# Group norm's logarithm and exponential after the next round's token copy, with key sums and the A and B products placed later

## What was changed

No operation is added, removed or resized; numbers that place the operations in their engines' queues differ.

- Group norm's Ln and Exp (ScalarE) go from plan times 17.0 and 17.1 to 21.0 and 21.6, which are 1.0 and 1.6 of the round after, behind the token copy at 0.5. Their consumers `d` and `e` (VectorE) go from 18.3 to 24.9, and `y` (GpSimd) from 18.8 to 27.5. The last unit of each pass keeps nearly its old places.
- The RMS norms' Ln goes from 16.9 to 0.95 of a round, and the scaling that follows them to 5.3 of that same round.
- `E` and `Ei` of the next unit (ScalarE) go from 0.05 and 0.1, ahead of the token copy, to 1.62 and 1.64.
- The key sums `ss` (TensorE) go from 11.9 to 13.2, and their three readers on VectorE from 13.91 to 14.5.
- `A`, `T` and `B` (VectorE) go from 14.55, 15.72 and 15.74 to 16.9, 17.2 and 17.9. The last additions of the solve stand at 15.45 and 15.75, the variance and centring at 16.5 and 16.6, the `WT` copies (ScalarE) at 17.4 and 17.7.
- The attention's last product on GpSimd goes from 5 to 9 behind its denominators.

```diff
@@ -282,7 +282,7 @@
     return 20.6 + 2.8 * c
 
 
-LN_AT = 16.9
+LN_AT = 0.95
 OPEN = [round(0.3 + 0.66 * q, 2) for q in range(30)]
 SPARE = [z for q, z in enumerate(OPEN) if q % 6 != 3]
 FREE = [3.35, 5.25, 5.9, 7.5, 9.4, 10.6, 12.5, 16.8, 18.9, 19.5]
@@ -303,7 +303,7 @@
 
 def quiet(z):
 
-    return min(t for t in STARTS if t > z) + 5.3 if -20.0 <= z < T_END else z + 0.9
+    return round_of(z) + 5.3 if -20.0 <= z < T_END else z + 0.9
 
 
 def open_places():
@@ -972,7 +972,7 @@
             ins.then_inc(S["pe_pr"].up((g, "rk" if part == 0 else "vg")), 1)
             if u.sample or (u.last and u.p != PS):
                 spent(w, "pe_pr", (g, "rk" if part == 0 else "vg"))
-        yield 11.9
+        yield 13.2
         E.wait_ge(S["dve_pr"], (g, "gs"))
         E.wait_ge(S["act_pr"], (g, "kk2"))
         E.wait_ge(S["dve_pr"], (g, "rkk"))
@@ -1509,7 +1509,7 @@
             elif u.last and u.p == NP - 1:
                 ins = cpa(K.pcarry[:, 8 * ct + j:8 * ct + j + 1], src[:, 255:256])
             ins.then_inc(up((g, nm)), 1)
-        yield 0.05
+        yield 1.62
         E.wait_ge(S["dve_pr"], (g, "S"))
         if u.sample:
             eo = K.EBs[:, :, 1:9]
@@ -1524,7 +1524,7 @@
                 E.wait_ge(S["dve_pr"], (g - 1, "A"))
                 E.wait_ge(S["pool_pr"], (g - 1, "R"))
         act(eo, src, AF.Exp, scale=-C0).then_inc(up((g, "E")), 1)
-        yield 0.1
+        yield 1.64
         E.wait_ge(S["act_pr"], (g, "E"))
         act(K.s[:, N], K.s[:, N], AF.Exp, scale=C0, bias=K.lnhalf[:, 0:1]).then_inc(up((g, "Ei")), 1)
         yield 3.4
@@ -1565,10 +1565,10 @@
         if g >= 1:
             E.wait_ge(S["dve_po"], (g - 1, "d"))
         act(K.m2[:, N], O[:, N], AF.Square, scale=1.0 / 64).then_inc(up((g, "m2")), 1)
-        yield 17.0
+        yield 17.9 if g in LAST else 21.0
         E.wait_ge(S["dve_po"], (g, "var"))
         act(K.m2[:, N], K.m2[:, N], AF.Ln, bias=GN_EPS).then_inc(up((g, "ln")), 1)
-        yield 17.1
+        yield 17.95 if g in LAST else 21.6
         E.wait_ge(S["act_po"], (g, "ln"))
         act(K.m2[:, N], K.m2[:, N], AF.Exp, scale=-0.5).then_inc(up((g, "rs")), 1)
 
@@ -2004,20 +2004,20 @@
         gs = K.gs[g % 3][:, N]
         E.wait_ge(S["act_pr"], (g, "tg"))
         stt(gs, gs, 1.0, P[:, 256:256 + n], ALU.add, ALU.mult).then_inc(up((g, "gs")), 1)
-        yield 13.91
+        yield 14.5
         E.wait_ge(S["pe_pr"], (g, "ss"))
         ts(K.kn[:, 0:n // 64], P[:, 256:256 + n // 64], 1e-12, ALU.add).then_inc(up((g, "kn")), 1)
-        yield 13.93
+        yield 14.51
         E.wait_ge(S["pool_pr"], (g, "V"))
         stt(vt[:, N], P[:, 0:n], 0.25, vt[:, N], ALU.mult, ALU.mult).then_inc(up((g, "t8")), 1)
-        yield 13.94
+        yield 14.52
         E.wait_ge(S["dve_pr"], (g, "kn"))
         if g >= 3:
             E.wait_ge(S["dve_sc"], (g - 3, "end"))
             if K.units[g - 3].sample:
                 E.wait_ge(S["act_sc"], (g - 3, "u2"))
         E.rcp(K.kn2[u.tri][:, 0:n // 64], K.kn[:, 0:n // 64]).then_inc(up((g, "kn2")), 1)
-        yield 14.55
+        yield 16.9
         if g >= 1:
             E.wait_ge(S["pe_sc"], (g - 1, "s2", 0))
         if u.sample:
@@ -2027,13 +2027,13 @@
         f3 = lambda z: z.rearrange("p (b t) -> p b t", t=b3)
         E.wait_ge(S["act_pr"], (g, "E"))
         stt(f3(K.AR[:, 0, N]), f3(K.k[:, N]), K.nkk[:, j:j + 1], ex, ALU.mult, ALU.mult).then_inc(up((g, "A")), 1)
-        yield 15.72
+        yield 17.2
         E.wait_ge(S["act_pr"], (g, "ta"))
         E.wait_ge(S["pool_pr"], (g, "t7"))
         if g >= 1:
             E.wait_ge(S["dve_pr"], (g - 1, "B"))
         stt(K.ta[:, N], K.ta[:, N], 1.0, K.k[:, N], ALU.add, ALU.mult).then_inc(up((g, "T")), 1)
-        yield 15.74
+        yield 17.9
         E.wait_ge(S["act_pr"], (g, "Ei"))
         E.wait_ge(S["dve_pr"], (g, "T"))
         stt(K.BTt[:, N], K.ta[:, N], vcol(V_KK, j), K.s[:, N], ALU.mult, ALU.mult).then_inc(up((g, "B")), 1)
@@ -2138,11 +2138,11 @@
         stt(K.m2[:, N], O[:, 256:256 + n], 1.0 / 64, K.m2[:, N], ALU.mult, ALU.subtract).then_inc(up((g, "var")), 1)
         yield 16.6
         stt(K.ot[g % 2][:, N], O[:, N], -1.0 / 64, K.ot[g % 2][:, N], ALU.mult, ALU.add).then_inc(up((g, "c")), 1)
-        yield 18.3
+        yield 18.9 if g in LAST else 24.9
         E.wait_ge(S["act_po"], (g, "rs"))
         E.wait_ge(S["dve_po"], (g, "c"))
         stt(K.ot[g % 2][:, N], K.ot[g % 2][:, N], K.hv[:, 16 + j:17 + j], K.m2[:, N], ALU.mult, ALU.mult).then_inc(up((g, "d")), 1)
-        yield 18.35
+        yield 18.95 if g in LAST else 24.95
         E.wait_ge(S["dve_po"], (g, "d"))
         E.wait_ge(S["dve_pr"], (g, "t8"))
         stt(K.ot[g % 2][:, N], K.ot[g % 2][:, N], K.hv[:, 24 + j:25 + j], K.v[g % 3][:, N], ALU.add, ALU.add).then_inc(up((g, "e")), 1)
@@ -2256,7 +2256,7 @@
         p, h, x = key[1:]
         if x[0] != "o":
             return
-        yield max(PLAN.end(key) + 0.15 + 0.45, den_at(p, h) + 5.0)
+        yield max(PLAN.end(key) + 0.15 + 0.45, den_at(p, h) + 9.0)
         dv = int(x[1])
         E.wait_ge(S["dve_mm"], (p, h, x))
         E.wait_ge(S["rdi"], K.mo[p, h])
@@ -2425,7 +2425,7 @@
         if g >= 1:
             E.wait_ge(S["pe_po"], (g - 1, "mv"))
         cp(K.ob[:, N], K.ot[g % 2][:, N]).then_inc(up((g, "ob")), 1)
-        yield 18.8
+        yield 19.4 if g in LAST else 27.5
         E.wait_ge(S["dve_po"], (g, "e"))
         E.wait_ge(S["dve_pr"], (g, "gs"))
         dst = K.yRS[:, j, :] if u.sample else K.yR[u.p % 2][:, j, 256 * u.blk:256 * u.blk + 256]
```

## The computation

```python
def _rmsnorm(x, g):
    return x * lax.rsqrt(jnp.mean(x * x, axis=-1, keepdims=True) + NORM_EPS) * g

def _wkv_step(S, inp):
    r, w, k, v, kk, a = inp
    sa = jnp.einsum('bhvk,bhk->bhv', S, kk)
    S = S * w[:, :, None, :] - sa[..., None] * (kk * a)[:, :, None, :] + v[..., None] * k[:, :, None, :]
    return S, jnp.einsum('bhvk,bhk->bhv', S, r)

def _rwkv7(...):
    ps = pf + mu * (prev - pf)
    r, k, v, wd, ad = jnp.split(ps, ...)
    w_log = -jax.nn.softplus(-(w0 + jnp.tanh(wd) @ w_up)) - 0.5
    decay = jnp.exp(-jnp.exp(w_log))
    a = jax.nn.sigmoid(a0 + ad @ a_up)
    kk = k * k_k
    kk = kk * lax.rsqrt(jnp.sum(kk * kk, axis=-1, keepdims=True) + 1e-12)   # the key sums
    k = k * (1.0 + (a - 1.0) * k_a)
    s_final, o = lax.scan(_wkv_step, wkv_state, (r, decay, k, v, kk, a))
    mean = jnp.mean(o, axis=-1, keepdims=True)                               # group norm
    var = jnp.mean(jnp.square(o - mean), axis=-1, keepdims=True)
    o = (o - mean) * lax.rsqrt(var + GN_EPS) * ln_g + ln_b
    return o + jnp.sum(r * k * r_k, axis=-1, keepdims=True) * v
```

## Baseline

| what | value |
|---|---|
| profiled execution, its own time | 2335.83 us |
| its slowest core (6), span | 2334.8 us; the eight cores 2302.2 to 2334.8 us, granted clock 0.923 to 0.935 |
| TensorE busy | 1801.8 us (77%) |
| VectorE, ScalarE, GpSimd busy | 1428.5 us (61%), 1219.9 us (52%), 861.1 us (37%) |
| chain that ended last | PE 44%, ACT 20%, DVE 16%, issue 11%, DMA 7%, POOL 2% |
| table loads on ScalarE | 147, 188.6 us, 1283 ns each |
| one group norm (timeline from 1024.23 us): Ln, Exp | 0.42 us, 0.41 us |
| one preparation (timeline from 1027.42 us): `E`, `Ei` | 0.45 us, 0.51 us |
| one round boundary on VectorE (from 1019.94 us): `A`, `T`, `B`; variance, centring; a stage's addition | 0.45, 1.44, 0.50 us; 0.41, 0.41 us; 0.28 us |

### One profiled run, no edit

One profiled execution on the slowest core, in us unless ns is written; L12 is line 12 of the kernel. 1 busy time (PEld: TensorE's weight loads), 2 busy tenths in 40 slices (PEclk: granted clock), 3 DMA queues, 4 the chain that ended last, 5 costly groups with the idle time before them and its releaser, 6 DMA issues.

```text
span 2334.8 us, 57309 instructions; the slowest of 8 cores (2302.2 to 2334.8 us)
## 1 busy us (share of the span) xinstructions
PE 1801.8 (77%) x21771; PEld 1074.2 (46%) x21771; DVE 1428.5 (61%) x3959; ACT 1219.9 (52%) x3031; POOL 861.1 (37%) x1755
## 2 busy tenths in 40 slices
PE   2886787778888876788788775778887787788886
PEld 1564444664444453444444442444444455445544
DVE  2665675555677654666676564656677666566655
ACT  2454555675555545555555544554554555555552
POOL 1442344443344422333444322243344243344432
PEclk9998898779999997999999997989999799899997
DMA  7477356994555556544564654445545345544453
GB/s 163 61 123 145 55 69 101 143 152 75 92 91 83 92 91 111 79 83 70 85 105 63 108 97 94 68 70 92 89 72 96 79 75 97 91 84 77 84 106 95
DMA packets 100038, 216.21 MB, mean 93 GB/s; under 512 B 43161, under 2 KB 45362, under 8 KB 99734
## 3 DMA queue, kind: packets, MB, share of 16 engines
q0 software_dynamic: 50336, 168.05, 45.7%
q1 hardware_dynamic: 49430, 44.49, 7.9%
HBM read 364.69 MB, written 15.86 MB: 163 GB/s over the span
## 4 chain that ended last, share of the span: by engine, by line
PE 44%; ACT 20%; DVE 16%; issue 11%; DMA 7%; POOL 2%; SPq 0%; DVEq 0%; ACTq 0%; POOLq 0%
PE ps L189 37%; ACT L198 6%; PE ps L192 3%; PE ps L195 3%; ACT s_m L198 2%; DVE s_dense L215 2%; DMA s_xt<-xall 2%; ACT s_dense L198 2%; DMA y<-s_xt 2%; ACT s_mb L198 1%; DVE s_M L215 1%; DVE s_xt L215 1%; ACT s_XZY L201 1%; ACT s_w L198 1%; DVE s_XZY L212 1%
## 5 line engine op out<-in xcount | busy, mean ns | idle before, releaser
L189 PE MATMUL ps<-s_xnT,s_ring 128*128 128x256 bf16 (+1 forms) x4384 | 934.2, 347 | 66.7 <-DVE s_dense L215 33.7
L189 PEld LDWEIGHTS ps<-s_xnT,s_ring 128*128 128x128 bf16 x4384 | 392.1, 102 | 276.2 <-issue 75.3
L201 ACT CAST s_XZY<-ps 128x256 bf16<-128x256 f32 (+2 forms) x816 | 258.1, 354 | 395.6 <-PE ps L189 384.0
L231 POOL DMA_DIRECT2D s_ring<-wall x288 | 167.9, 584 | 433.1 <-PE ps L189 411.5
L212 DVE TENSOR_TENSOR s_XZY<-ps,s_XZY 128x128 bf16<-128x128 f32 (+1 forms) x672 | 176.7, 281 | 119.4 <-ACT s_XZY L201 107.9
L189 PEld LDWEIGHTS ps<-s_XZY 64*64 64x64 bf16 x5792 | 148.5, 110 | 163.9 <-issue 68.2
L189 PE MATMUL ps<-s_XZY 64*64 64x64 bf16 (+1 forms) x5792 | 206.5, 206 | 21.7 <-DVE s_XZY L212 13.1
L198 ACT ACT_TABLE_LOAD x147 | 188.6, 1283 | 27.3 <-DVE s_maskS L227 24.7
L198 ACT ACTIVATE s_dense<-ps 128x512 f32<-128x512 f32 (+3 forms) x208 | 117.5, 567 | 150.7 <-PE ps L189 149.1
L215 DVE SCALAR_TENSOR_TENSOR s_dense<-s_dense,ps 128x512 f32<-128x512 f32 (+1 forms) x168 | 109.8, 654 | 131.4 <-ACT s_dense L198 79.8
L198 ACT ACTIVATE s_mb<-ps,s_vecs 128x256 f32<-128x256 f32 (+1 forms) x216 | 102.6, 476 | 72.1 <-PE ps L189 68.9
(11 more groups left out here) (254 smaller groups left out, 4088.0 us busy)
## 6 DMA issues: line engine op xcount, KB each, us to landing
s_ring<-wall POOLq DMA_DIRECT2D x288, 512.0 KB, 6.4
s_xt<-xall SPq DMA_DIRECT2D x34, 512.0 KB, 8.3
y<-s_xt SPq DMA_DIRECT2D x17, 512.0 KB, 4.5
s_R<-ck POOLq DMA_DIRECT2D x16, 512.0 KB, 9.6
s_R<-cv POOLq DMA_DIRECT2D x8, 512.0 KB, 11.6
s_dense<-cv POOLq DMA_DIRECT2D x8, 512.0 KB, 9.8
s_dense<-rdd SPq DMA_DIRECT2D x16, 256.0 KB, 5.3
s_R<-swkv SPq DMA_DIRECT2D x16, 256.0 KB, 9.9
```

Source lines behind the costliest of these rows:

```text
L189: return self.put(self.e.matmul(out, lhsT, rhs, start=start, stop=stop))
L201: return self.put(self.e.copy(out=out, in_=in_))
L231: return self.e.dma_start(out=out, in_=in_)
```

## Timing with the edit

Run time went up by 0.71%.

The changed kernel took 2345.94 us (median; 2329.76 us for the kernel before in the same measurement): a ratio of 1.0071, interval 1.0048 to 1.0094. It is 0.7% slower, where 2.7% faster had been forecast. Ratios leave out executions in which one die ran at a lower clock than the other, such as those of 2410.22 us before and 2458.47 us after.

The account below looks back on a forecast made before the run. The prediction took TensorE's waits at the round boundary, behind the last WT copy and the key sums' gate, as what the change acts on: 2331 - 95 - 25 + 55 = 2266 us; it predicted 2268 us, range 2225 to 2325 us.

Parts of the forecast that it names:

- The gain at the `WT` copies: At the round boundary, the solve's transposes queue behind the last WT copy: 80 to 110 of TensorE's 110.1 us come back.
- The key sums: At the gate ahead of the key sums, TensorE waits 46.3 us: about 25 us of it come back.
- The price behind the token copy: Behind ScalarE's token copy, 4.35 us of work enter a 3.41 us gap; first-stage copies come 0.6 to 1.2 us late: 40 to 70 us.
- The strongest way to the other side: Token-copy gap delays the solve's first stage 2 us and more, B holds the transposes: 2360 us; no separate chance given.

## Review

### Why the prediction was wrong

The forecast was 2268 us with a range of 2225 to 2325 us, and the change was measured at a ratio of 1.0071, 2345.94 us. The main cause: the change made two holds, places where an operation stands in an in-order queue ahead of a short one on which TensorE waits. One is on VectorE, where group norm's scaling `d` and addition `e` stand ahead of the update of the state matrix M0; the other is on ScalarE, where the tanh into `ta` stands ahead of the `WT` copies and now has to wait for a late `B`. Undoing either one took more off the time than the whole 0.7%. With `d` and `e` alone moved from 4.9 to 3.8 of a round, the changed kernel took 0.9840 of the time before; with the tanh into `ta` alone moved behind the `WT` copies it took 0.9886; with that move and `d` and `e` behind the M0 update, 0.9773.

- **Group norm's consumers were left out of the sum.** This is the step that failed first. The forecast counted what Ln and Exp leave and where they go, and never asked where `d` and `e` land on VectorE. They land between `k` and the M0 update of the state chain. TensorE's wait for that update rose from 35.2 to 107.7 us. Moved only behind the update, `d` and `e` held the next scaling of `U` instead (56.4 to 111.4 us) and the gain was 25 us; moved to 3.8 of a round, where VectorE waits for ScalarE anyway, they gave 0.9840 / 1.0071 = 0.977, 2.3%.
- **The gain at the `WT` copies.** Of TensorE's 110.1 us of waiting for them, 80 to 110 us were to come back; 58 us did. The forecast took the transposes' start to be set by VectorE's `A`, `T` and `B`; it did not see that ScalarE's tanh into `ta`, which stands ahead of the `WT` copies, has to wait for that `B`. ScalarE waited there for 142.3 us. With `A`, `T` and `B` at their old places the wait for `WT` went from 110.1 to 0.8 us, and with `ta` behind the copies too. This is also why two halves that are each faster than before (0.9966 for group norm's moves, 0.9928 for key sums, `A`, `T` and `B`) are slower together: with the table loads at their old place ahead of the tanh, a late `B` made it wait only 3.9 us.
- **The key sums.** The forecast took back about 25 of the 46.3 us that TensorE waited for the gate `gs` ahead of them; the whole wait is gone. The step was right in kind and too small.
- **The price behind the token copy, 40 to 70 us.** The two table loads, Ln, Exp, `E` and `Ei` did move there, but not all of it comes ahead of the solve's first copies (into `XZY`): in the 63 prompt rounds of the slowest core the second load stands ahead of them in 15 rounds only. Also, with `E` and `Ei` gone from ahead of it, the token copy starts 0.84 us behind the transposes instead of 1.52 us. The first copy into `XZY` starts 6.75 us behind the transposes instead of 6.67 us (all medians, slowest cores), 0.1 us later and not 0.6 to 1.2. TensorE's wait for these copies over the whole solve rose from 5.5 to 26.6 us. The term was too large, on the side that would have made the kernel faster.
- **The clock was not in the sum.** TensorE's busy time for the same matmuls rose by 27 us (mean of six cores). Per core, the time at the lower clock level (1.2 GHz), worked out from the granted clock and the span, rose from 337 to 392 us (mean of the eight); half of the extra 55 us, an estimate of what it costs, is 28 us. On the slowest cores the lower level took 30% of the first 4 us behind the transposes before, behind TensorE's idle time at the round boundary, and 14% after. At 12 to 16 us it took 11% before and 31% after. Just ahead of that, from 8 to 12 us, TensorE was busy for 82% of the time before and 61% after; more than half of its waiting for the M0 update falls there. With `d` and `e` behind the M0 update the share at 12 to 16 us was 22%, and the lower level took 372 us in all, and with them at 3.8 of a round 368 us: the hold has a part in it, and not the whole. In one round of the changed kernel, whose transposes start at 1038.24 us, the clock was 0.50 from 1048 to 1054 us:

```profile
1048.00:1054.00 6.00, 4.94 (x31) 2.26 (x30) 3.90 (x12) 1.31 (x4) 4.55 (x7) 0.50 0.54 89
```

  It fell between 1047.5 and 1048.0 us (0.78 over that half microsecond), ahead of this round's idle time before the M0 update, which begins at about 1048.5 us. The idle time before the fall is that for the copies into `XZY`, behind the second table load:

```profile
1045.79 0.32 PE L189 MATMUL ps<-s_XZY 64*64 64x64 bf16 x8 [1.29 <-ACT s_XZY L201]
```

  The Trainium skill ("TensorE: Matmul & The Clock Gate", Part 1, on the clock gate) tells of two levels, the lower one following on idleness. By that rule the trace agrees: from 1042 to 1058 us every half microsecond reads 0.50 or 1.00 except the two in which the clock changes, and the lower level moved with the idle time.
- **The strongest way to the other side,** 2360 us by the first stage coming late and `B` holding the transposes, had half of the mechanism: `B` did hold them, through `ta`. The first stage's delay was small, and the state chain's hold on VectorE was not in it.

Added up on the slowest cores, TensorE's waits changed by -58 us (`WT`), -46 us (the gate), +72.5 us (M0), +2.7 us (`U`) and +21 us (`XZY`), -8 us in all, against the 65 us that the forecast took off; the slower clock then cost more than was left of the gain.

What stays open: the waits for the M0 update and for `U` still add up to 124.0 us with `d` and `e` at 3.8 of a round, against 88.9 us before. That place and `ta` behind the `WT` copies were not tried together. What the table loads cost behind the token copy, in waits and in clock, was not measured by itself; TensorE's wait for the copies into `XZY` is 26.6 to 30.0 us in every kernel that has them there. The RMS norms' Ln, `y` and the attention product were not moved one by one.

### What to carry to other kernels

When an operation moves to another place in a queue, list its consumers too, and for each the short operation that now stands behind it on its own engine; a wait counter of the engine at the end of the chain shows which one was hit. When the change makes a buffer free later, look for the next writer of that buffer on every in-order engine, and for what stands behind that writer. If two halves of a change are each faster and the whole is slower, look for such a pair (a later release in one half, a wait that the other half uncovers), and try the order of two instructions before giving up either half.

### What the runs showed of the hardware

- The addition `e` (128x256 f32, two SBUF inputs) has a median of 484 ns in the kernel before and 827 ns in the changed one, with a longest of 3420 ns; in the changed kernel's round from 1048.15 to 1048.98 us it runs beside a GpSimd product:

```profile
1047.87 0.83 POOL L212 TENSOR_TENSOR s_w<-s_w,s_k 128x256 f32<-128x256 f32 x1 [3.36 <-DVE s_k L215]
```

  Of its 64 prompt instances on the slowest core of the changed kernel, 53 overlap a GpSimd instruction and have a median of 0.83 us; the 11 that overlap none have one of 0.48 us. With `d` and `e` at 3.8 of a round instead of 4.9 its median is 485 ns again. So the place also made the work itself longer: `d` and `e` take 30 of the 33.5 us by which VectorE's busy time rose (1428.5 to 1462.0 us; 1451.2 us with `d` and `e` at 3.8). The Trainium skill ("GPSIMD Engine Reference", section 1, Specifications) says that GpSimd shares its SBUF interfaces with VectorE, with contention for instructions with two SBUF inputs; the trace agrees, 0.48 against 0.83 us.
- A table load costs 1.28 us wherever it stands, and the next function starts at once: the load from 1039.92 us ends at 1041.20 and Ln starts at 1041.22 us. A load can wait for the input of the function behind it: the one at 1043.58 us started 0.55 us after ScalarE had become free, released by TensorE as the tanh behind it needed ([0.55 <-PE ps L189]), so that idle time did not hide it. Over the changed kernel such waits for TensorE ahead of table loads are 42.1 us.
- With a long idle stretch taken from one point of a round and others made at another, the lower clock level moved along: its share fell from 30% to 14% in the first 4 us of a round and rose from 11% to 31% at 12 to 16 us, with 337 and 392 us at the lower level in all.
